# Opening with on-chip ones, another order of the projections, and loads tied to the ends of rotations in an 8-core encoder

## The edit

The two blocks of ones are written by VectorE, not loaded. The first ScalarE instruction reads them, and not the small table `sm`, whose load moves from ScalarE's queue to the head of SyncE's. The first query and value weights are recorded behind the first piece of x, and the value weights wait for its first half (WV0 = 0); three later loads name the sixth load of x as their predecessor, as before. The order of the projections (FILL), the lead of each rotation (AHEAD), and the priorities are other ones. Each output weight and each residual tile waits for the end of a named rotation (WO_AFTER, X_AFTER). In the output projection fewer tiles are seeded with x by ScalarE (the third list of BY_ACT). In norm 1 the pairing of squares moves from tile 1 to tile 3. In the scheduler the cost of attention matmuls, the DMA rates and the start of the engines differ. WQ0 and X1 have values that add no predecessor.

```diff
--- before.py
+++ after.py
@@ -35,12 +35,12 @@
 
 
 
-FILL = 'p1 v10 p2 v11 p3 v20 v21 p4 p5 p6 p7'.split()
-AHEAD = [2, 0, 0, 1, 1, 0, 0, 2]
-PRI_P = [-1100, 3500, 4500, 6750, 5800, 2050, 5050, 6250]
-PRI_R = [4750, 3400, 3100, 3600, 1500, 3550, 5150, 5950]
-PRI_V = [0, -3890, 6410]
-PRI_F = {3: 15100, 5: 8100}
+FILL = 'p1 p2 v10 v11 p3 v21 v20 p4 p5 p6 p7'.split()
+AHEAD = [2, 0, 4, 1, 1, 1, 0, 2]
+PRI_P = [-1100, 1750, 600, 3950, 5200, 2500, 6650, 5100]
+PRI_R = [3750, 300, -1400, 3400, 5900, 1050, 6850, 5550]
+PRI_V = [0, -5390, 6710]
+PRI_F = {3: 14400, 5: 9800}
 
 PEB = [7]
 WIN_ORDER = ((((0, 0),), ((1, 0), (2, 0)), ((0, 1),), ((1, 1), (2, 1))), (((1, 0), (1, 1)), ((2, 0), (2, 1)), ((0, 0), (0, 1))),
@@ -49,12 +49,16 @@
 WIN_W = 13568
 HS_PRI = 0
 HOT = (2200, 9200, 6700)
-BY_ACT = [[(2, 0), (2, 1), (3, 0), (3, 1)], [], [(2, 1), (1, 0), (3, 1), (3, 0), (2, 0)], [(2, 0), (3.0, 0), (3.5, 0)]]
+BY_ACT = [[(2, 0), (2, 1), (3, 0), (3, 1)], [], [(3, 0)], [(2, 0), (3.0, 0), (3.5, 0)]]
 FIN_W = 512
 OUT_AFTER = 11
-PAIRED = [(3, 1), (2, 3), (1, 2), (1, 1), (4, 1)]
-OPEN = (2, 2)
-WO_AFTER = 4
+PAIRED = [(3, 1), (2, 3), (1, 2), (1, 3), (4, 1)]
+OPEN = (5, 5, 5)
+WQ0 = -1
+WV0 = 0
+X1 = -1
+WO_AFTER = [3, 3, 3, 3, 5, 5, 5, 2]
+X_AFTER = [7, 5, 5, 7]
 WQ_AFTER = True
 V1_ENG = 'pool'
 PS_BASE = 1 << 20
@@ -123,7 +127,7 @@
         self.ops.append(o)
         return o
 
-    LAT_PE, LAT_X, DMA_BW = 0.45, 0.2, 320e3
+    LAT_PE, LAT_X, DMA_BW = 0.45, 0.2, 340e3
 
     def schedule(self):
         for o in self.ops:
@@ -142,7 +146,7 @@
         for o in self.ops:
             if o.nwait == 0:
                 release(o)
-        free = {e: 0.0 for e in self.ENGS}
+        free = {e: 0.8 for e in self.ENGS}
         both = {"dve": 0.0, "pool": 0.0}
         span, mark, work, full = 8192 / 2400.0, 30.0, 0.0, True
         queues = {"sp": [], "pool": [], "act": []}
@@ -162,7 +166,7 @@
                 if not on:
                     clock = stop
                     continue
-                rate = self.DMA_BW / len(on)
+                rate = (240e3 if clock < 12 else 310e3 if clock < 25 else self.DMA_BW) / len(on)
                 stop = min(stop, clock + min(h[1] for h in on) / rate)
                 for h in on:
                     h[1] -= (stop - clock) * rate
@@ -171,7 +175,7 @@
                 for q in queues.values():
                     if q and q[0][0] <= clock and q[0][1] < 1.0:
                         o = q.pop(0)[2]
-                        o.done = clock + 1.2
+                        o.done = clock + (1.2 if len(on) < 2 else 3.0)
                         hit = True
                         for s in o.succ:
                             s.ready = max(s.ready, o.done)
@@ -386,9 +390,9 @@
         def c_dve(n, fast):
             return 0.15 + 0.00053 * n if fast else 0.16 + 0.00104 * n
 
-        def MMS(mms, R, W, scale=1.0, each=None):
-
-            cost = cells = 0.0
+        def MMS(mms, R, W, scale=1.0, each=None, base=0.0):
+
+            cost, cells = base, 0.0
             for m in mms:
                 nn, mm = 1, 1
                 for s in m[2].shape[1:]:
@@ -507,7 +511,7 @@
                     chan, nfill(chan), 128 * kc * cols_ * 4)
             if after is not None:
                 d.deps.add(after)
-            return buf.ap[:, 0:kc * cols_].rearrange("p (c f) -> p c f", c=kc)
+            return buf.ap[:, 0:kc * cols_].rearrange("p (c f) -> p c f", c=kc), d
 
 
 
@@ -588,12 +592,14 @@
 
         def load_wq(u, after=None):
             if u < 7:
-                wq_ap[u] = load_w(Wq[u % 3], wqk_d[u], 8, 256, "wq%d" % (u % 3), after)
+                wq_ap[u], d = load_w(Wq[u % 3], wqk_d[u], 8, 256, "wq%d" % (u % 3), after)
             else:
-                wq_ap[u] = load_w(Wq[u % 3], wqk7_d, 8, 128, "wq%d" % (u % 3), after)
+                wq_ap[u], d = load_w(Wq[u % 3], wqk7_d, 8, 128, "wq%d" % (u % 3), after)
+            return d
 
         def load_wv(g, after=None):
-            wv_ap[g] = load_w(Wv[g], wv_d[g], 8, 320, "wv%d" % g, after)
+            wv_ap[g], d = load_w(Wv[g], wv_d[g], 8, 320, "wv%d" % g, after)
+            return d
 
         def load_x_chunk(tt):
             xb = Xin[tt]
@@ -602,30 +608,37 @@
                     d = DMA("sp", arena[:, xb[0].off + 4096 * hf:xb[0].off + 4096 * hf + 4096].bitcast(F32),
                             xT_d[0][:, 2048 * hf:2048 * hf + 2048], [], [b.r() for b in xb[4 * hf:4 * hf + 4]],
                             "xh%d" % hf, 0, 1 << 20)
+                    xl0.append(d)
                 return d
             f = arena[:, xb[0].off:xb[0].off + 8192].bitcast(F32).rearrange("p (c t) -> p c t", c=8)
             for hf in range(2):
                 d = DMA("sp", f[:, 4 * hf:4 * hf + 4, :], xv[tt][:, 4 * hf:4 * hf + 4, :],
                         [], [xb[c].r() for c in range(4 * hf, 4 * hf + 4)], "xi%d" % (2 * tt + hf), 0, 1 << 20)
+                xl0.append(d)
+                if tt == 1 and hf == 0 and X1 >= 0:
+                    d.deps.add(w0[X1])
             return d
 
 
         p.pri = -1000
-        xl = [load_x_chunk(tt) for tt in range(4)]
-        DMA("act", sm.ap, sm_d, [], [sm.r()], "sm", 0, 128 * NSM * 4)
-        DMA("pool", cst.ap[:, 0:C_SEL], cst_d[:, 0:C_SEL], [], [cst.r(0, C_SEL)], "cst", 0, 128 * C_SEL * 4)
-        load_wq(0)
-        load_wv(0)
-        ACT(rst[0].ap[:, 0:1], sm.ap[:, S_EPS:S_EPS + 1], AF.Ln, [sm.r()], [rst[0].r(0, 2)], 1, ps=False)
+        for c, v in ((C_ON, 1.0 / 1024.0), (C_O1, 1.0)):
+            p.op("dve", lambda e, a=cst.ap[:, c:c + 128], v=v: e.memset(a, v), [], [cst.r(c, c + 128)], 0.2)
+        DMA("sp", sm.ap, sm_d, [], [sm.r()], "sm", 0, 128 * NSM * 4)
+        xl0 = []
+        load_x_chunk(0)
+        w0 = [load_wq(0, xl0[WQ0] if WQ0 >= 0 else None), load_wv(0, xl0[WV0] if WV0 >= 0 else None)]
+        for tt in range(1, 4):
+            load_x_chunk(tt)
+        ACT(rst[0].ap[:, 0:1], cst.ap[:, C_O1:C_O1 + 1], AF.Ln, [CR1], [rst[0].r(0, 2)], 1, ps=False)
         DMA("sp", cosf.ap, rope_d[0], [], [cosf.r()], "cosf", 0, 1 << 20)
         DMA("sp", sinf.ap, rope_d[1], [], [sinf.r()], "sinf", 0, 1 << 20)
-        load_wv(1, xl[OPEN[0]])
-        load_wq(1, xl[OPEN[1]])
+        load_wv(1, xl0[OPEN[0]])
+        load_wq(1, xl0[OPEN[1]])
         DMA("pool", cst.ap[:, C_SEL:NCST], cst_d[:, C_SEL:NCST], [], [cst.r(C_SEL, NCST)], "cst2", 0,
-            128 * (NCST - C_SEL) * 4).deps.add(xl[OPEN[1]])
-        DMA("pool", bd64.ap, bd_d, [], [bd64.r()], "bd", 0, 1 << 16).deps.add(xl[3])
-        load_wv(2, xl[3])
-        load_wq(2, xl[3])
+            128 * (NCST - C_SEL) * 4).deps.add(xl0[OPEN[2]])
+        DMA("pool", bd64.ap, bd_d, [], [bd64.r()], "bd", 0, 1 << 16).deps.add(xl0[7])
+        load_wv(2, xl0[7])
+        load_wq(2, xl0[7])
 
         pp = _Ring([0, 1])
 
@@ -797,7 +810,7 @@
                                 mms.append((PS(bd, oc0, oc0 + nn, rows=hs(h)), ones1[:, 0:64], pa, st0, st1))
                 wr = [PR(bo), PR(bd)] if nl == 2 else [PR(bo)]
                 MMS(mms, [P.r(), CR1] + [Vb[g].r(sl * 1024 + kt * 64, sl * 1024 + kt * 64 + 64) if nl == 2 else V1[g].r(kt * 128, kt * 128 + 128)
-                                      for (_, kt, _, _, _) in parts for (_, sl, _, _) in lanes], wr, 0.8 if nl == 2 else 1.0)
+                                      for (_, kt, _, _, _) in parts for (_, sl, _, _) in lanes], wr, 0.66 if nl == 2 else 1.0)
                 cur[1] = False
                 if fin:
                     evacuate(B_)
@@ -867,7 +880,7 @@
                 if split:
                     yield masks, mms, rd, wr
                 else:
-                    MMS(masks + mms, rd, wr, 1.0 if on_pe else 0.75)
+                    MMS(masks + mms, rd, wr, 1.0, {1: 0.083 if nl == 2 else 0.134, 4: 0.133, 16: 0.131}[D], 0.08 * len(masks))
                 P = Pb[pP.next()]
                 ACT(P.ap[:, 0:wide], psum[:, 512 * sb:512 * sb + wide], AF.Exp, wr, [P.r(0, wide)], wide, scale=0.125)
                 if on_pe:
@@ -1032,7 +1045,7 @@
 
         def load_wo(us):
             for i in us:
-                DMA("pool", wo_t[i].ap, wo_d[i], [], [wo_t[i].r()], "wo%d" % i, 0, 128 * 4096).deps.add(rope_end[WO_AFTER])
+                DMA("pool", wo_t[i].ap, wo_d[i], [], [wo_t[i].r()], "wo%d" % i, 0, 128 * 4096).deps.add(rope_end[WO_AFTER[i]])
 
         nxr = [0]
 
@@ -1047,9 +1060,10 @@
                         for h in range(2):
                             DMA("pool", o[:, :, 256 * h:256 * h + 256],
                                 xT_d[0][:, 2048 * h + 256 * c:2048 * h + 256 * (c + m)].rearrange("p (c t) -> p c t", c=m),
-                                [], w, "xr%d" % nxr[0], 0, m << 17)
+                                [], w, "xr%d" % nxr[0], 0, m << 17).deps.add(rope_end[X_AFTER[0]])
                     else:
-                        DMA("pool", o, xv[tt][:, c:c + m, :], [], w, "xr%d" % nxr[0], 0, m << 18)
```

(10 more changed lines are left out.)

## What the kernel has to compute

```python
def reference(x, ...):                       # x: (8, 2048, 1024) float32, DEPTH = 2
    for i in range(DEPTH):
        h = rms_norm(x, norm_mix[i])
        if i % N_MIXERS == 0:
            x = x + dilated_attention_mixer(h, *mixer_params[i])
        else:
            x = x + short_conv_mixer(h, *mixer_params[i])
        x = x + sq_relu_mlp(rms_norm(x, norm_mlp[i]), *mlp_params[i])
    return rms_norm(x, final_norm)

def rms_norm(x, g):
    y = xf * lax.rsqrt(jnp.mean(xf * xf, axis=-1, keepdims=True) + EPS)
    return (y * g.astype(jnp.float32)).astype(x.dtype)

def dilated_attention_mixer(h, w_qkv, q_norm, k_norm, w_o):
    qkv = h @ w_qkv                          # 15 heads of 64, in 3 groups of 5
    q, k, v = jnp.split(qkv, 3, axis=-1)
...
    q = rope(rms_norm(q, q_norm), pos)
    k = rope(rms_norm(k, k_norm), pos)
    for g in range(N_GROUPS):                # (window, dilation): (128,1), (512,4), (2048,16)
...
        o_g, lse_g = dilated_window_group(q[:, :, sl], k[:, :, sl], v[:, :, sl], DIL_RATES[g], radius)
...
    wts = jax.nn.softmax(jnp.stack(lses, axis=0), axis=0)
...
    return o.reshape(Bn, S, ATTN_WIDTH) @ w_o

def short_conv_mixer(h, w_in, conv_w, w_out):
    b, c, u = jnp.split(h @ w_in, 3, axis=-1)
    u = c * u
    # y: centred width-3 convolution of u along the sequence
...
    return (b * y) @ w_out

def sq_relu_mlp(h, w_up, w_down):
    a = jax.nn.relu(h @ w_up)
    return (a * a) @ w_down
```

## The kernel as it stood

| what | value |
|---|---|
| median of 3 runs | 1352.2 us (1351.55 to 1352.2) |
| the profiled execution's own time | 1353.18 us |
| its span on the slowest core | 1351.3 us |
| spans of the eight cores | 1347.5 to 1351.3 us |
| granted TensorE clock, mean of a core | 0.991 to 0.995 |
| PE busy | 1310.8 us (97%) |
| DVE busy | 1008.0 us (75%) |
| ACT busy | 767.1 us (57%) |
| chain that ended last | PE 94%, DMA 3%, DVE 2% |

### One profiled run, no edit

How to read it: one execution, slowest core, us unless ns; L and a number is a source line. 1 busy time by engine, 2 the same in 40 slices (tenths; PEclk the granted TensorE clock), 3 DMA queues, 4 the chain that set the end, 5 groups by cost and what they waited for, 6 DMA issues and landing times.

```text
span 1351.3 us, 20737 instructions; the slowest of 8 cores (1347.5 to 1351.3 us)
## 1 busy us (share of the span) xinstructions
PE 1310.8 (97%) x6707; PEld 624.3 (46%) x6707; DVE 1008.0 (75%) x1640; ACT 767.1 (57%) x1289; POOL 97.6 (7%) x154
## 2 busy tenths in 40 slices
PE   3999999899999999999999999999999999999997
PEld 2555653444444444444444444444444444444445
DVE  2767657898777677677678789888787667676588
ACT  2667667898762651742768445543751742733765
POOL 3100001200000000000000000000000000000032
PEclk8999999999999999999999999999999999999999
DMA  9852428560022222222225132360132222223206
GB/s 255 181 145 70 111 56 185 168 201 1 1 48 47 48 34 45 47 48 49 51 72 143 32 61 36 54 180 1 21 54 36 48 48 48 46 34 63 48 16 250
DMA packets 28681, 103.98 MB, mean 77 GB/s; under 512 B 3888, under 2 KB 6304, under 8 KB 25376
## 3 DMA queue, kind: packets, MB, share of 16 engines
q0 software_dynamic: 16928, 58.99, 24.4%
q1 hardware_dynamic: 10960, 43.11, 9.5%
q10 hardware_dynamic: 688, 0.56, 0.1%
HBM read 131.63 MB, written 12.70 MB: 107 GB/s over the span
## 4 chain that ended last, share of the span: by engine, by line
PE 94%; DMA 3%; DVE 2%; issue 1%; ACT 1%; POOL 0%; DVEq 0%; SPq 0%; ACTq 0%; POOLq 0%
PE psum L404 94%; DMA arena<-wv 2%; DVE arena L422 1%; DMA arena<-scr 1%; DVE arena L425 1%; ACT arena L417 0%; DMA scr<-arena 0%; ACT arena L432 0%; POOL arena L438 0%; DVE arena L1131 0%; ACT arena L658 0%; DVE arena L555 0%; ACT psum L417 0%; SPq L438 0%; DVEq L366 0%
## 5 line engine op out<-in xcount | busy, mean ns | idle before, releaser
L404 PE MATMUL psum<-arena 128*128 128x512 bf16 (+6 forms) x6707 | 1310.8, 363 | 32.7 <-DMA arena<-cst 13.8
L404 PEld LDWEIGHTS psum<-arena 128*128 128x128 bf16 (+2 forms) x6707 | 624.3, 101 | 719.0 <-issue 78.3
L422 DVE TENSOR_TENSOR arena<-arena,psum 128x512 f32<-128x512 f32 (+2 forms) x328 | 226.9, 704 | 73.9 <-PE psum L404 68.1
L417 ACT ACTIVATE arena<-psum 128x512 bf16<-128x512 f32 (+3 forms) x296 | 190.8, 659 | 84.0 <-PE psum L404 73.6
L1131 DVE TENSOR_TENSOR arena<-arena 128x512 bf16<-128x512 bf16 (+1 forms) x454 | 229.1, 534 | 12.2 <-ACT arena L554 2.9
L422 DVE TENSOR_TENSOR arena<-arena 128x512 f32<-128x512 f32 (+4 forms) x215 | 181.9, 872 | 27.1 <-ACT arena L417 11.8
L417 ACT ACTIVATE psum<-psum 128x512 f32<-128x512 f32 x144 | 84.1, 584 | 202.6 <-PE psum L404 194.5
L422 DVE TENSOR_TENSOR psum<-arena,psum 128x512 f32<-128x512 f32 x144 | 100.2, 696 | 122.8 <-PE psum L404 111.4
L425 DVE SCALAR_TENSOR_TENSOR arena<-arena 128x512 bf16<-128x512 f32 (+4 forms) x210 | 157.0, 792 | 17.9 <-ACT arena L417 17.6
L432 ACT COPY arena<-psum 128x512 f32<-128x512 f32 (+1 forms) x177 | 105.1, 595 | 113.3 <-PE psum L404 109.6
L432 ACT CAST arena<-psum 128x512 bf16<-128x512 f32 (+2 forms) x132 | 81.4, 621 | 69.6 <-PE psum L404 68.4
(11 more groups left out here) (28 smaller groups left out, 114.3 us busy)
## 6 DMA issues: line engine op xcount, KB each, us to landing
arena<-wup POOLq DMA_DIRECT2D x32, 512.0 KB, 5.0
arena<-wdn POOLq DMA_DIRECT2D x32, 512.0 KB, 5.0
arena<-xT SPq DMA_DIRECT2D x8, 1024.0 KB, 24.5
arena<-arena SPq DMA_DIRECT2D x30, 256.0 KB, 3.1
arena<-scr SPq DMA_DIRECT2D x28, 256.0 KB, 4.5
arena<-xT POOLq DMA_DIRECT2D x6, 1024.0 KB, 11.9
arena<-win POOLq DMA_DIRECT2D x12, 512.0 KB, 5.4
outT<-arena SPq DMA_DIRECT2D x12, 512.0 KB, 2.8
```

The source lines that it names most:

```text
L404: i = e.matmul(o, lhsT=l, rhs=r, start=s0, stop=s1, skip_group_check=True)
L417: return p.op("act", lambda e: e.activation(out=out, in_=in_, func=func, **kw), R, W, c_act(n, ps) + (0.09 if scale is not None and not is ...
L422: return p.op(eng, lambda e: e.tensor_tensor(out=out, in0=in0, in1=in1, op=op), R, W, cost)
```

## Forecast, written ahead of the run

TensorE, busy 97 per cent of the span, was taken as the bound, so only its idle or throttled places pay. 1352.2 - 1.2 (opening) - 2.5 (end of the attention) = 1348.5 us, range 1342 to 1355.

## Timing with the edit

The edit hardly moved the run time (-0.34%).

The changed kernel takes 1347.8 us (median of nine runs, 1346.9 to 1349.3) against 1352.2 us before (nine runs, 1351.35 to 1353.1). The ratio is 0.9966, with an interval of 0.9958 to 0.9975: faster by 4.6 us, give or take about 1.2 us.

What follows compares the result with a forecast made beforehand.

Steps and rivals of the forecast that it cites:

- the opening: Start of the kernel, TensorE waiting for constants and first weights: weights landing sooner reach the end, 0.7 + 0.5, about 1.2 us.
- the end of the attention: Three stretches between 210 and 280 us: of 9.4 us of idling and low clock, 2.5 us expected to be recovered.
- The removed load: Load of the ones before the query weights: 0.71 us of issue, and 128 KB at 250 GB/s, an estimated 0.5 us.
- The first norm: In the opening: can start some 2 us earlier, which the wait for the value weights swallows again.
- Pacing the value weights behind x: In the opening: issued at about 9.4 us, while query weights hold the queue until 20.0 us, so no loss.
- Fewer seeded tiles: Output tiles seeded by ScalarE: fewer help little, since VectorE gets the adds.
- the moved pair of squares: Norm 1: moving one paired tile to another leaves the number of matmuls unchanged, 0.
- The case made for the other side: Attention starved by the new order: two more gaps of 2 to 3 us, a clock dip, 1357 us; chance of slower 0.24.

## Afterwards

### Why the prediction came out right, and where its parts were wrong

The forecast was 1348.5 us, by 1.2 us gained in the opening and 2.5 us at the end of the attention; the kernel takes 1347.8 us. The total is right by luck, because two wrong terms cancelled: the opening gave 4.2 to 4.6 us, the attention nothing that can be seen. The main cause of the gain is the load of the ones that no longer stands at the head of GpSimd's DMA queue: with the ones written on the chip and nothing else changed the kernel took 0.9969 of the time before (4.2 us less), and with the load put back at its place, into a buffer that nobody reads, 0.9998.

1. **The removed load was sized at 1.2 us** (0.7 us of issue and 0.5 us for its bytes). This step failed. Without the load the query weights landed at 15.7 instead of 19.3 us and the value weights at 22.6 instead of 26.4 us (medians of the cores), three times that. The issue cannot have counted: GpSimd's queue sent its first packet at 6.3 us with the load and at 6.5 us without it (medians of the cores), long after its issues, which stand at 1.6 to 2.8 us. The bytes were the wrong measure: the first row of the query weights went out at 10.5 us with the load in front and at 6.5 us without it. While x streams in on the other queue, the two queues of this kernel send about equal numbers of packets; the 64 KB are 128 rows, and from 9 to 12 us on the slowest core that queue sent 110 packets with 0.10 MB beside 106 packets with 0.75 MB of x. At that pace 128 rows take 128 / 110 x 3 = 3.5 us, an estimate from these rows, near the 3.6 us measured. A load of the same 64 KB added to the changed kernel delayed the query weights by 2.7 us as 128 rows and by 0.9 us as 16 rows. The trace before had the hint: a 64 KB load issued at 1.57 us, whose readers waited until 13.76 us, while the 512 KB behind it needed only 6.2 us more (19.9 us).

   The Trainium skill, in "DMA: Bandwidth & Descriptors", section "Queues, rings and completion order", says that each DMA engine takes the queues in turn, a packet at a time. The near equal packet counts of the two queues (106 and 110, 53 and 54) agree with it. The 104 packets beside 79 of x that were counted while the added short rows went out do not, if each record of the profile is one such packet. The section also gives about 9 to 17 descriptors to a packet; no run here shows that figure.

2. **The first norm was said to start some 2 us earlier, and the wait for the value weights to swallow that.** Right in what it comes to. With the ones on the chip but the load kept, TensorE's first matmuls started at 10.7 us on the slowest core instead of 13.8, and the time stayed at 0.9998 of before. The wait that swallowed it was that for the query weights, which grew from 4.4 to 6.8 us; that for the value weights stayed at 2.7 us (3.0 before). With the whole new opening the start moves more than predicted, from 13.1 to 9.2 us in the median of the cores.

3. **Pacing the value weights behind x was said to lose nothing.** Right: they land at 22.4 us (median of the cores) with the whole new opening and at 22.6 us with the ones alone, where they are issued at once. The prediction put the query weights ahead of them until 20.0 us; they landed at 15.4 us, still well behind the paced issue at 8.5 to 9.5 us. The new opening in full is worth 0.9966, the ones alone 0.9969; sm's place in another queue and the earlier table load hide in that difference, which is within the noise.

4. **The end of the attention was given 2.5 us of the 9.4 us of idling and low clock counted in three windows between 210 and 280 us.** This step failed. With the new order and the old opening the kernel took 1.0005 of the time before (0.9995 to 1.0015), so at most 0.7 us was gained. The new order changes which wait ends where: on the slowest cores the gap at 210 us fell from 2.5 to 0.8 us, but from 250 to 260 us, a window that the count had left out, the idle time rose from 2.1 to 4.0 us and the clock fell from 0.91 to 0.75. The time lost to idling and low clock from 200 to 300 us is 11.8 us before and 11.4 after, in the median of the cores; executions with the order of before spread from 10.6 to 11.8 us. A stretch full of idle time says what could be won there, not that another order wins it.

5. **Fewer seeded tiles and the moved pair of squares were given nothing.** They were not run by themselves; they are inside the 1.0005.

The case made for the other side, a starved attention at 1357 us, did not come about: the order alone costs at most 2.0 us.

### What to carry to other kernels

At the start of this kernel, where all engines wait for the first loads while another queue brings long rows, a small load of many short rows ahead of the first weights cost by its rows more than by its bytes. In such an opening, constants that an engine can write, or that can wait, do not belong at the head of that queue. Compare how long a load takes to land with its size; a load of 64 KB with 12 us beside one of 512 KB with 18 us was the mark here. And when a change bundles a certain small step with a reordering, run the two apart with the order of all other instructions held fixed, since their sum can come out right by chance.

### What the runs showed of the hardware

- In the opening of this kernel two busy queues sent packets in about equal numbers (106 and 110 in 3 us), so the bytes went to the one with the long packets: 0.75 MB against 0.10 MB, and 0.43 against 0.22 MB once the short rows were gone. It is no strict alternation: short rows added to the changed kernel went 104 to 79 of x. The added 64 KB delayed the next load by 2.7 us as 128 rows, by 0.9 us as 16 rows.
- GpSimd's queue sent nothing before 5.5 us on any core of any run, though its first load was issued at 1.6 us; SyncE's queue had moved 0.82 MB of x by 6 us on the slowest core of before. What holds GpSimd's queue until then is not shown.
- The lost turns were not lost bytes. While the short rows passed, x moved at 0.75 MB in 3 us, not 0.43 to 0.47 as in the kernels without them, and the second half of its first piece was there at 13.2 us on the slowest core of before, and at 15.2 us on that of the changed kernel. That cost nothing that can be seen there: TensorE worked on from 15.01 to 20.10 us.
- On the slowest core the clock's dip comes earlier and is about as large. The windows of the changed kernel have the granted clock at 0.66 from 20 to 30 us and 1.00 from 30 to 40, where before had 0.81 and 0.85. The changed kernel first:

```profile
10.00:20.00 10.00, 5.81 (x28) 3.36 (x27) 3.57 (x9) 3.03 (x9) 2.20 (x4) 1.00 1.00 239
20.00:30.00 10.00, 7.43 (x31) 3.72 (x31) 6.74 (x12) 3.79 (x7) 3.69 (x3) 0.66 1.00 332
30.00:40.00 10.00, 9.36 (x53) 5.00 (x52) 7.62 (x10) 7.64 (x15) 4.39 (x5) 1.00 1.01 307
```

```profile
10.00:20.00 10.00, 1.86 (x8) 1.07 (x9) 4.54 (x10) 4.39 (x12) 3.22 (x6) 1.00 1.03 250
20.00:30.00 10.00, 7.02 (x36) 4.50 (x37) 4.10 (x9) 1.41 (x4) 3.60 (x4) 0.81 1.00 295
30.00:40.00 10.00, 9.49 (x53) 5.48 (x52) 4.10 (x5) 7.27 (x16) 6.18 (x8) 0.85 1.01 322
```

  Busy time times the missing clock is 7.43 x 0.34 = 2.5 us after and 7.02 x 0.19 + 9.49 x 0.15 = 2.8 us before. The dip is not on every core: in the first 60 us six cores have one before and four after. In the median of the cores TensorE's idle time in these 60 us fell from 21.5 to 16.6 us, and the loss by the clock from 1.4 to 0.7 us: the gain of the opening is mostly idle time.
